# Hybrid attention, short-conv and MLP block on eight cores: one stream of query and key projections 18 groups ahead, weights stored as loaded tiles, seams in another order

**Trace summary.** One profiled execution on the slowest core, in us unless ns is written; L12 is line 12 of the kernel. 1 busy time (PEld: TensorE's weight loads), 2 busy tenths in 40 slices (PEclk: granted clock), 3 DMA queues, 4 the chain that ended last, 5 costly groups with the idle time before them and its releaser, 6 DMA issues.

```text
span 2538.3 us, 36964 instructions; the slowest of 8 cores (2517.2 to 2538.3 us)
## 1 busy us (share of the span) xinstructions
PE 2325.1 (92%) x11720; PEld 1127.3 (44%) x11720; DVE 1353.7 (53%) x1925; ACT 811.1 (32%) x1408; POOL 730.9 (29%) x802
## 2 busy tenths in 40 slices
PE   2899989898987799999999999978999986999998
PEld 2455544454544344444444444433444432444443
DVE  3442345565655544535445354667677675565554
ACT  1552343445452313123132231334444431111111
POOL 0000175400001121121211212424455563544544
PEclk9999998999999999999999999989999998999999
DMA  9642845225219421121111210955323377445442
GB/s 245 163 166 75 249 125 163 79 47 109 57 40 154 107 64 67 75 76 67 42 67 76 75 67 26 164 121 135 129 75 122 95 162 179 166 166 182 175 174 99
DMA packets 185075, 293.49 MB, mean 116 GB/s; under 512 B 38324, under 2 KB 138420, under 8 KB 176824
## 3 DMA queue, kind: packets, MB, share of 16 engines
q1 hardware_dynamic: 109080, 246.04, 27.9%
q0 software_dynamic: 74080, 41.95, 13.2%
q10 hardware_dynamic: 1728, 3.15, 0.4%
HBM read 231.33 MB, written 101.71 MB: 131 GB/s over the span
## 4 chain that ended last, share of the span: by engine, by line
PE 76%; DMA 6%; DVE 5%; issue 4%; ACT 4%; POOL 2%; SPq 1%; DVEq 0%; ACTq 0%; POOLq 0%
PE ps L494 15%; PE ps L401 13%; PE ps L470 11%; PE ps L339 9%; PE ps L412 9%; PE ps L418 4%; PE ps L222 4%; PE ps L435 4%; DMA big<-w_ada 2%; PE ps L424 2%; DMA big<-w 2%; DMA big<-x 1%; DVE big L955 1%; SPq L1432 1%; POOL big L1274 1%
## 5 line engine op out<-in xcount | busy, mean ns | idle before, releaser
L470 PE MATMUL ps<-big 128*128 128x512 bf16 x1792 | 404.1, 389 | 45.1 <-DVE big L1108 35.2
L494 PE MATMUL ps<-big 128*128 128x512 bf16 x1792 | 390.2, 381 | 17.0 <-DMA big<-w 17.0
L339 PE MATMUL ps<-big 128*128 128x512 bf16 x1536 | 364.4, 385 | 0.0
L401 PE MATMUL ps<-big 128*128 128x512 bf16 x1536 | 337.9, 381 | 6.0 <-DMA big<-hTd 6.0
L470 PEld LDWEIGHTS ps<-big 128*128 128x128 bf16 x1792 | 177.8, 100 | 270.8 <-issue 72.0
L494 PEld LDWEIGHTS ps<-big 128*128 128x128 bf16 x1792 | 175.8, 98 | 231.1 <-issue 21.7
L1274 POOL TENSOR_TENSOR big<-big 128x512 bf16<-128x512 f32 x192 | 200.5, 1076 | 242.1 <-ACT big L755 241.9
L412 PE MATMUL ps<-big 128*128 128x512 bf16 x1024 | 233.6, 381 | 3.2 <-DVE big L1006 2.4
L401 PEld LDWEIGHTS ps<-big 128*128 128x128 bf16 x1536 | 150.1, 98 | 185.9 <-issue 9.8
L339 PEld LDWEIGHTS ps<-big 128*128 128x128 bf16 x1536 | 145.7, 99 | 155.0 <-issue 12.5
L969 DVE TENSOR_TENSOR big<-ps,big 128x512 f32<-128x512 f32 x128 | 137.9, 1077 | 119.3 <-PE ps L389 82.3
(11 more groups left out here) (149 smaller groups left out, 2913.3 us busy)
## 6 DMA issues: line engine op xcount, KB each, us to landing
big<-x SPq DMA_DIRECT2D x64, 512.0 KB, 6.5
fd<-big SPq DMA_DIRECT2D x128, 256.0 KB, 2.9
big<-fd SPq DMA_DIRECT2D x32, 1024.0 KB, 7.6
big<-w_ada SPq DMA_DIRECT2D x16, 1024.0 KB, 6.2
x1s<-big SPq DMA_DIRECT2D x32, 512.0 KB, 2.7
big<-x1s SPq DMA_DIRECT2D x32, 512.0 KB, 4.2
out<-big SPq DMA_DIRECT2D x32, 512.0 KB, 2.7
big<-w POOLq DMA_DIRECT2D x56, 256.0 KB, 8.9
```

The lines of the kernel that those rows point to most:

```text
L339: mm = E.matmul(self.psf(b), lhsT=w[:, k, m, :], rhs=self.h_chunk(tc)[:, k, :], start=k == 0, stop=k == 7)
L401: mm = E.matmul(self.psf(b), lhsT=self.wc[c // 4][:, (1, 2, 0)[m], k, (c % 4) * 128:(c % 4) * 128 + 128], rhs=self.hc[t % 2][:, k, :], sta ...
L470: mm = E.matmul(self.psf(b), lhsT=self.w1t[q][:, wi, k, c * 128:(c + 1) * 128], rhs=h[hi][:, k, :], start=first and k == 0, stop=k == 3, s ...
L494: mm = E.matmul(self.psf(b), lhsT=rows[:, j, :], rhs=self.w2t[q][:, c, wi, :], start=first and j == 0, stop=j == 15, skip_group_check=True)
```

**Timings so far.**

| what | us |
|---|---|
| three runs, median | 2542.09, 2545.82, 2937.76; 2545.82 |
| profiled execution | 2539.94 |
| its span, slowest core (core 5) | 2538.3 |
| spans of the eight cores | 2517.2 to 2538.3 |
| PE matmul busy | 2325.1 (92%) |
| DVE, ACT, POOL busy | 1353.7, 811.1, 730.9 |

**Reference program.**

```python
mod = (silu(c) @ w_ada + b_ada)                        # 6 vectors of 1024: shift, scale, gate, twice
h = rmsnorm(x, g_norm_mix) * (1 + scale1) + shift1
q, k, v, cb, cc, cx, g_a, g_b = split(h @ w_in)        # q, k, v: 12 heads of 128
# attention: 3 groups of 4 heads, (window, dilation) = (128,1), (512,4), (2048,16), ALiBi bias, causal
# each query: itself and 128 keys at its dilation; the 3 groups merged by their softmax denominators
y_attn = o_attn @ w_branch_attn                        # o_attn: 4096 x 512
y_conv = (cb * causal_conv3(cc * cx)) @ w_branch_conv
merged = sigmoid(g_a + b_a) * y_attn + sigmoid(g_b + b_b) * y_conv
x = x + gate1 * (merged @ w_out)
h2 = rmsnorm(x, g_norm_mlp) * (1 + scale2) + shift2
x = x + gate2 * (square(relu(h2 @ w_mlp_in)) @ w_mlp_out)   # inner width 4096
return rmsnorm(x, g_norm_final)
```

**Modification.** Nothing that is computed changes; order, addresses and the layout of the weights in DRAM do.

- **Projections.** The 192 query and key groups are one stream. 18 groups (`LEAD`) run ahead of the first pair, and then each pair gp runs group gp + 18, whatever its head. The 24 conv groups of t = 0 fill the last 18 pairs (gp 174 to 191). Evacuations of the projections follow the same stream.
- **Layout.** The host stores each weight as the tile that a load wants, so a tile comes by one or two DMAs with long rows in place of two to four: `wqk` 1 for 2, `wcv` 1 for 3, `wg` 4 tiles of 2 for 3 tiles of 4, `w1` 1 for 4, `w2` 2 for 4.
- **Prologue.** Four `wst` tiles, loaded in eight halves of 1 MB with a semaphore each and no wait. `wv0` now waits for the first tile's second half (semaphore `wst1`), `wv1` and `wv2` for the last half of all (`wst7`).
- **Conv and gates.** `hc[0]` (the chunk of hT that conv reads) lies elsewhere, so that its load waits for the last projection group instead of scores 175. Loads `wg(1)`, `wg(2)` stand on POOL ahead of the conv taps, behind pair 175; `wg(3)` and `w_out` follow the last merge. At t = 0 the sigmoid groups of f = 0 and 1 come ahead of both branches.
- **MLP.** Loads of `w1` tiles 0 to 6 are issued earlier or in other places. ACT copies P1 of step n + 1 ahead of the last two relus of step n. In G = 3, POOL issues each `w2` load ahead of the last two squares of its step, DVE makes the `w2` sums a step later, the first `f_sums` stand after step 5, and tiles 7 and 8 after the loop. The first group of MLP out takes its products as P1, P2, P6, P7 and on.

```diff
-        for n in range(16):
-            self.pe_proj(E, 0, n)
+        for u in range(LEAD):
+            self.pe_proj(E, *divmod(u, 16))
...
-            for n in self.units(hi, pm):
-                if hi < 11:
-                    self.pe_proj(E, hi + 1, n)
-                else:
-                    self.pe_conv(E, 0, n, self.fill)
+            if gp + LEAD < 192:
+                self.pe_proj(E, *divmod(gp + LEAD, 16))
+            for n in self.conv_units(gp):
+                self.pe_conv(E, 0, n, self.fill)
...
-        for f in range(8):
+        for f in range(2):
+            self.pe_sigmoids(E, 0, f)
+        for f in range(2):
+            self.pe_branches(E, 0, f)
+        for f in range(2, 8):
             self.pe_gate(E, 0, f)
...
+    def conv_units(self, gp):
+
+        n, c = LEAD, gp - 192 + LEAD
+        return range((c * 24 + n - 1) // n, ((c + 1) * 24 + n - 1) // n) if c >= 0 else ()
...
+        if g == 0:
+            products[1:3] = products[2:0:-1]
...
+            if m == 3 and n < 31:
+                self.act_p1(E, n + 1)
...
-                if G == 3 and i:
-                    for q in ((), (0,), (1,), (2, 3), (4,), (5,), (6,), (7,))[i]:
+                if G == 3:
+                    for q in ((), (), (0,), (1,), (2, 3), (4,), (5,), (6,))[i]:
                         self.dve_w2(E, q)
-        self.dve_f_sums(E, 0)
+                    if i == 5:
+                        self.dve_f_sums(E, 0)
+        self.dve_w2(E, 7)
         self.dve_w2(E, 8)
...
         for g in range(3):
-            if g == 1:
-                E.wait_ge(sem('wst1'), 16)
+            E.wait_ge(sem('wst%d' % (1, 7, 7)[g]), 16)
...
                 self.wait_full(E, ('pv', 175))
                 self.pool_wg(E, 1)
+                self.pool_wg(E, 2)
...
+                if n >= 24 and m == 2:
+                    for q in ((0,), (1,), (2, 3), (4,), (5,), (6,), (7,), (8,))[n - 24]:
+                        self.pool_w2(E, q)
...
-            if n >= 24:
-                for q in ((0,), (1,), (2, 3), (4,), (5,), (6,), (7,), (8,))[n - 24]:
-                    self.pool_w2(E, q)
...
         for cg in range(4):
-            if cg == 3:
-                E.wait_ge(sem('adA'), 8)
-            E.dma_start(out=self.wst[cg % 3], ...
+            for h in range(2):
+                E.dma_start(out=self.wst[cg][:, 4 * h:4 * h + 4, :], ...
...
-        self.wait_full(E, ('sc', 175))
+        self.wait_full(E, ('qk', 11, 7))
         E.wait_ge(sem('hTd'), 128)
```

More of the change, by code:

```diff
@@ L405, in pe_gate, with pe_sigmoids, pe_branches @@
     def pe_gate(self, E, t, f):
[L406 to L409, removed]
+        self.pe_sigmoids(E, t, f)
+        self.pe_branches(E, t, f)
+    def pe_sigmoids(self, E, t, f):
+        (wb, wg), c = self.wgt[f // 2], slice(128 * (f % 2), 128 * (f % 2) + 128)
+        h = self.hc[t % 2]
+        if t == 0 and f % 2 == 0:
+            E.wait_ge(self.sem('wg%d' % (f // 2)), 32)
+        for m, name in ((0, 'ga'), (8, 'gb')):
             b = self.take(E, (name, t, f))
             for k in range(8):
-                mm = E.matmul(self.psf(b), lhsT=w[:, m + k, :], rhs=h[:, k, :], start=k == 0, stop=k == 7)
+                mm = E.matmul(self.psf(b), lhsT=wg[:, m + k, c], rhs=h[:, k, :], start=k == 0, stop=k == 7)
             mm.then_inc(self.full[b], 1)
+    def pe_branches(self, E, t, f):
+        (wb, wg), c = self.wgt[f // 2], slice(128 * (f % 2), 128 * (f % 2) + 128)
         b = self.take(E, ('yc', t, f))
@@ L417, in pe_gate @@
         for k in range(8):
-            mm = E.matmul(self.psf(b), lhsT=w[:, 4 + k, :], rhs=self.yT[:, k, :], start=k == 0, stop=k == 7)
+            mm = E.matmul(self.psf(b), lhsT=wb[:, 4 + k, c], rhs=self.yT[:, k, :], start=k == 0, stop=k == 7)
         mm.then_inc(self.full[b], 1)
@@ L423, in pe_gate @@
         for k in range(4):
-            mm = E.matmul(self.psf(b), lhsT=w[:, k, :], rhs=self.oTc[:, k, :], start=k == 0, stop=k == 3)
+            mm = E.matmul(self.psf(b), lhsT=wb[:, k, c], rhs=self.oTc[:, k, :], start=k == 0, stop=k == 3)
         mm.then_inc(self.full[b], 1)
@@ L521, in act @@
         self.act_bias(E, 0)
-        for n in range(16):
-            if n % 2 == 0:
-                self.act_proj(E, 0, n)
+        for u in range(0, LEAD, 2):
+            self.act_proj(E, *divmod(u, 16))
         for gp in range(192):
@@ L535, in act @@
                 self.act_ada(E, 2 * hi - 1)
-            for n in self.units(hi, pm):
-                if hi == 11:
-                    self.act_conv(E, 0, n)
-                elif g or n % 2 == 0:
-                    self.act_proj(E, hi + 1, n)
+            u = gp + LEAD
+            if u < 192 and (g or u % 2 == 0):
+                self.act_proj(E, *divmod(u, 16))
+            for n in self.conv_units(gp):
+                self.act_conv(E, 0, n)
             if j and g == 0 and pm < 8:
@@ L793, in dve @@
                     self.dve_row(E, i)
-        for n in range(16):
-            if n % 2 == 1:
-                self.dve_proj(E, 0, n)
+        for u in range(1, LEAD, 2):
+            self.dve_proj(E, *divmod(u, 16))
         for gp in range(192):
@@ L807, in dve @@
                 self.dve_ada(E, 2 * hi - 1)
-            for n in self.units(hi, pm):
-                if hi == 11:
-                    self.dve_conv(E, 0, n)
-                elif g == 0 and n % 2 == 1:
-                    self.dve_proj(E, hi + 1, n)
+            u = gp + LEAD
+            if u < 192 and g == 0 and u % 2 == 1:
+                self.dve_proj(E, *divmod(u, 16))
+            for n in self.conv_units(gp):
+                self.dve_conv(E, 0, n)
             if j and g == 0 and pm < 8:
@@ L1500, in sp @@
                     self.sp_h2(E, G + 1)
-                if G == 3 and i == 2:
+                if G == 3 and i == 1:
                     self.sp_f(E, 0)
```

161 lines of the change are left out of this document (80 added, 81 removed).

**After the run.** Faster: a run takes 1.4% less time than it did.

The changed kernel takes 2508.4 us (median; 2506.9 to 2509.05) against 2542.09 for the kernel before (2540.78 to 2545.82). The ratio is 0.9863, 95% interval [0.9841, 0.9886]: 34 to 35 us less, clear of the noise but under 2%, where 2493 was forecast. Two later sets of runs gave 0.9862 [0.9844, 0.9879] and 0.9856 [0.9843, 0.987].

What follows compares the result with a forecast made beforehand. PE has no gap from 866 to 1649 us, so only other windows could win: 12.5 + 13.5 + 3 + 8 + 4.5 + 2.5 + 6.5 = 50.5 off 2539.94 gives 2489.5; with 4 for undisturbed runs, 2493, range 2476 to 2514.

Steps and rivals of the forecast that it cites:

- conv: Last head with its conv: groups spread over 18 pairs, about 70 us against 78, so -8 (-3 to -12).
- gates: Gates at t = 0: two more groups ahead of the first branch cover the wait for `oTc`, -4.5 (-3 to -7).
- MLP out: Start of MLP out: last `w2` load issued two squares earlier, as two DMAs, -6.5 us (-2 to -10).
- heads: Attention heads: one group in each pair covers boundaries, and the wait at head 1 shrinks, -13.5 us (-8 to -16).
- clock: Starts of heads 1 and 2: without the wait, one place of lower PE clock goes, -3 us (0 to -9).
- the prologue: Before the V projections: last `w_ada` half lands earlier, V starts 15 us earlier, some given back, -12.5 (-5 to -16).
- the first quarter of MLP in: Start of MLP in, P1's copies two relus earlier: nothing to win, 0, with +-2 us for the seams.
- G = 3: Last quarter of MLP in: earlier `w2` issue and later sums meet fewer gaps, -2.5 us (+1 to -6).
- rival D: Whole kernel: only issue order counts, more DMA bytes per row change nothing, 2509 us; chance 0.15.
- Rival B: V projections become bound by loads, so the prologue gains 5 instead of 12.5, 2500.5 us; chance 0.12.
- rival C: POOL's four loads hold the first conv tap longer; conv and gates win nothing, 2505.5 us; chance 0.15.
- rival E: MLP in: P1's copies hold back relus and squares, stopping PE in steady steps, 2577 us; chance 0.03.

Runs made afterwards that it cites:

- the three runs: Three profiled runs of the changed kernel with no edit, the first and two later controls: 2508.4, 2512.75 and 2509.13 us.
- the `w2` kernel: The changed kernel with the `w2` loads behind all six squares of their step again: 2513.62 us, ratio 0.9841 [0.9753, 0.993].

**Why the prediction was right or wrong.**

The time lies in the range and within 2%, the outcome that had 0.54. The terms of conv, gates and MLP out came out in sign and near their size, heads and clock at three quarters of it; the prologue won a quarter of its term, the first quarter of MLP in lost where 0 was taken, G = 3 won nearly nothing, and the time was forecast 15 us too good. It lies in the range of 2476 to 2514 only as that was widened for conv and heads; the errors of the terms alone gave 2480 to 2506. That rival D's sum (2509) is nearest in number is in part luck: of its parts, G = 3 came true, the heads did in sign, and the rate of the prologue did not.

- **Prologue, mis-sized, and the largest miss.** The load rate was taken as 300 GB/s and was 285, and the last half of `w_ada` landed at 45.89, 2.5 us later than the 43.4 of the sum. From the landing to V took 10.7 us, for 10.6 taken. V starts 10.2 us earlier, not 15: 2.5 of the difference is this rate, and 2.1 is that the 15 were counted from core 5, where V began so much after the median core. The step that failed is the next one, "giving a little of that back": I let 2.5 us go, and the V stage gave back 7.2. What was held back was counted as 6 MB, `wv1`, `wv2` and four x rows. The x rows were not held back: they are issued from 13.10 on, beside `w_ada`. And `wv2` is not wanted "after eight groups", at 71, but in the 33rd, at 135.6, so that it too stood ahead of rows that PE wanted sooner. What the sum left out is the query and key weights, 2 MB that POOL issues as soon as the sums are done, before at 61.9 and now at 49.33, ahead of x rows 8 to 11. Rival B named the place (V bound by loads) but not the rows that were late, nor the loads in front of them; what is left at the end of V, 2.9 us, is less than its 5. Moving the query and key loads gave 4 to 6 us back.
- **Layout.** The kernel with the V weights early has the long rows too, and starts V no earlier than the kernel before. For the prologue that is rival D, the order counts and not the rows; the new order with the old rows was not run. The Trainium skill, "DMA: Bandwidth & Descriptors", section "Issuing engines are not separate DMA queues", which the prediction weighed, says that loads of all engines interleave on the same 16 engines; x rows that SP issued took 14.6 to 16.8 us beside two of POOL's loads and 6.6 to 11.0 without, which agrees.
- **Heads, right.** -2.1 and -2.0 per g = 1 or 2 head, as derived; g = 0 heads cost +0.8 to +1.7 against +1. The exponential's waits did not fall to 25 us but from 55.9 to 48.0: the g = 0 heads alone hold 36.3 of them, and held 33.7 before, so the 25 could not be, and the conv stall's 5.77 is among the rest.
- **Gate columns and clock, half right.** The wait at head 1 fell by 2.6 us, as taken, and the lower clock stays behind it (0.55 in the 6 us after). The place of lower clock that went is the start of head 2. PE also comes earlier to head 3, and POOL's sums, whose loads wait for the sums ahead, gain less: a new wait of 2.15 us and the lower clock behind it, so head 2 takes 39.0 to 41.0 us in the three runs against 39.9, instead of 2.1 less. At head 1 the prediction asked what is late next, at the later heads it did not. Two pairs later for the matmuls were worth 8.9 us.
- **Conv and gates, right.** 14.4 of 16, and part by part: head 10 -3.3 for -3.5, conv -7.0 for -8, the gates at t = 0 -4.1 for -4.5 (first of the three runs). The stall forecast as "about 6 us" is 5.77, with its cause as said (one stall, not eight: rival C falls). The wait for `oTc` fell from 6.14 to 3.40.
- **MLP in, wrong in its zero.** "nothing to win: 0" held for the steady second quarter (102.2 against 102.1 us; rival E, a stall in each step, falls). In the first quarter the same move costs 2 to 3 us, where ACT also has the norm and the flip of the last rows in its stream. The +-2 for the seams were taken for the loads and sums of `w1`; what stands behind the copies on ACT there was not looked at.
- **G = 3, mis-sized.** -0.3 for -2.5. The `w2` sums met POOL more often: on a core 15 to 17 of the 28 large ones take over 1 us in the changed kernel, 5 to 7 before, and all 36 together 36.2 us in place of 28.2. The prediction had this case, with all sums slow, as the upper end of its term.
- **MLP out, right.** -7.1 for -6.5; PE used the load 12.7 us after its issue, for 13 taken. But the split between it and G = 3 is arbitrary, as the `w2` kernel shows.
- **Timed and profiled.** I added 4 us for the runs above the profile; the changed kernel's runs do not lie above its profile, which is 4 us the other way.

**What to carry to other kernels.**

When a stage starts earlier because its loads were put first, list every load that was queued behind them, with the time at which each is wanted, and put those that are wanted last behind everything; here 2 MB wanted at 254 us stood ahead of rows that PE lacked from 72 us on. After a wait is covered, the engine reaches the next meeting point earlier, so check each later one, not only the one edited. A move inside a loop must be costed at the loop's seams too, where an in-order engine has other work in its stream.

**What the runs showed of the hardware that was not expected.**

- How long a load took depended on what flew beside it. Of the x rows of 0.5 MB, rows 8 to 11 took 7.4 to 8.1 us without POOL's loads of query and key weights and 10.4 to 14.9 beside them; rows 12 to 15 took 14.6 to 16.8 when the two loads started with them, and 6.6 to 11.0 with none of POOL's loads in flight.
- A `w2` sum on DVE that takes 0.69 us took 3.40 us when POOL issued two loads and began its squares; 12 of the 24 cores of the three runs have such a sum. The changed kernel, DVE and then POOL, timeline:

```profile
2041.89 3.40 DVE L1110 TENSOR_TENSOR big<-big 128x1024 bf16<-128x1024 bf16 x1
2045.39 0.69 DVE L1112 TENSOR_TENSOR big<-big 128x1024 bf16<-128x1024 bf16 x1
```

```profile
2041.19 1.48 POOL L1378 DMA_DIRECT2D big<-w  x2
2042.68 2.05 POOL L1297 TENSOR_TENSOR big<-big 128x512 bf16<-128x512 f32 x2
```

In the earlier trace rows the cost of POOL beside it was 1.27 for 0.69. The Trainium skill, "SBUF — State Buffer", section "SBUF: two separate sides", has one of the two hold a shared port pair for a whole instruction; 3.40 us is longer than one square (1.0), so on top of such a hold something else must count. Its time covers the rest of the issue (0.78), both squares (2.06) and 0.56 us more. With the loads back behind the squares no `w2` sum takes over 1.57 us on any core, so it goes with loads issued ahead of squares; what it is about them, no run here shows.
